# Last PEER layer: a limit on the first gathers, the norm ahead of the low parts, and six extra TensorE multiplications

## The chip, the cores and the metric

The kernel runs on the eight cores of one Trainium2 chip. Every core runs the same program on its own copy of the inputs: the first layer is computed for all 512 tokens on each core, and the last part of the second layer for 64 tokens of its own, which it returns. No core waits for another. A core has five engines that each work through their own list of instructions: TensorE (PE, matrix products), VectorE (DVE), ScalarE (ACT), GpSimd (POOL) and SyncE (SP, which only starts transfers). They wait for each other through semaphores, which the end of an instruction or of a transfer counts up.

The metric is the device time of the slowest core, in microseconds. Before the change it is 2246.15 us, the median of three runs (2245.73 to 2252.45).

## The reference, cut to what matters

The model has two residual layers, each with a mixer and a PEER feed-forward part. The change is in the last PEER part and the end of the program:

```
def peer_ffn(h, w_q, sub_keys, u_tab, v_tab):
    q = jnp.einsum('bsd,de->bse', h, w_q)....reshape(B, S, PEER_HEADS, 2, PEER_HALF)
    s = jnp.einsum('bshcd,hckd->bshck', q, sub_keys)
    top_s, top_i = lax.top_k(s, K)                      # 16 of 128 keys, for both halves
    cand = (top_s[..., 0, :, None] + top_s[..., 1, None, :]).reshape(B, S, PEER_HEADS, K * K)
    best_s, best_c = lax.top_k(cand, K)
    ids = i1 * PEER_NKEYS + i2                          # 16 experts a head and token
    g = jax.nn.softmax(best_s, axis=-1)
    ...
        act = jax.nn.gelu(jnp.einsum('btd,bthkd->bthk', xb, u_tab[idb]))
        w = gb * act
        return jnp.einsum('bthk,bthkd->btd', w, v_tab[idb])
...
h = h + peer_ffn(rmsnorm(h, ffn_norm_g[layer]), ...)
return rmsnorm(h, final_g)
```

Each token has 8 heads of 16 experts, and each expert is a row of 1024 numbers (4 KB) in `u_tab` and another in `v_tab`. Both tables have 16384 rows and stay in HBM.

## The kernel before, in words

`own_layer` does the last PEER part for the core's 64 tokens. The 128 partitions hold the 64 tokens twice: one half of the partitions works on four of the eight heads, the other half on the other four. So a core has 4 x 16 = 64 picks, and one pick is an indirect transfer (a gather) of 128 rows of 4 KB. There are 64 gathers from `u_tab` and 64 from `v_tab`, 128 in all. GpSimd issues them in the order of `Gather.order` (32 of `u`, then by turns 16 of `v` and 16 of `u`). They go to 28 slots in four pieces of memory (`own_room_a` 8, `own_room_b` 8, `own_room_c` 4, `own_room_d` 8). From gather 28 on, an issue waits until the row that lay in its slot has been used (`used`).

The stage in order:

- TensorE ends the projection of the mixer (L1105, semaphore `summed`) and transposes the 16 key blocks (L2487, `keysT`). It then waits for `normed`.
- ScalarE rounds the query weights of the first two column blocks to their high parts, in four pieces each (L2519, `w_hi`). Its square root for the norm (L2558) stands behind all eight pieces.
- VectorE makes five low parts of those weights (L2726, `split_lo`), adds the projection to the tokens (L2735), sums the squares (L2737), ends the norm by four Newton steps (L2715 to L2721) and writes the normed tokens (L2744, `normed`).
- TensorE transposes them (L2492). ScalarE and VectorE make their high and low parts (L2564, L2748). VectorE then makes the last three low parts of the weights.
- TensorE computes the queries of four column blocks: `product(0)` and `product(1)` (L2453, L2454: high and low weights), then `whole_product(2)` and `(3)` (L2460). ScalarE copies the queries out (L2529, `q_out`), TensorE transposes them (L2469 or L2471, `turn`), ScalarE places them (L2536, `place`), TensorE multiplies them by the keys (L2479, L2480, `scores`), and ScalarE copies the scores out (L2541, `scores_out`).
- VectorE picks the experts from the scores (L2622 to L2710) in three groups of heads: head 0, head 1, and heads 2 and 3 together. The first two groups release the first 32 gathers of `u` (`ids`).
- After the third group VectorE uses the gathered rows one by one: a dot product for each row of `u` (L1455), a multiply-add for each row of `v` (L1467, L1460, L1464). ScalarE does the gelu for 16 picks at a time (L1441). The final norm and the store of the result end the program.

The order of the work on each engine is the order in which the program is written; nothing reorders it. GpSimd's list in this stage is short: four small fills, then the gathers, with these waits:

```
if n in FREED:                         # gather 8 waits for product 1, gather 20 for product 3
    pool.wait_ge(S["q"], FREED[n])
if group > known:                      # the picks of this group are known
    pool.wait_ge(S["ids"], group)
```

## Time and profile before

| | us |
|---|---|
| median of three runs | 2246.15 |
| the profiled execution, its own time | 2257.87 |
| its span, first to last instruction of the slowest core (core 3) | 2256.2 |
| spans of the eight cores | 2199.4 (core 7) to 2256.2 (core 3) |
| busy in the span of core 3: TensorE / VectorE / GpSimd / ScalarE | 1801.3 / 1648.0 / 1172.6 / 761.8 |

The busy times are sums over the whole program. The stage of the change is the last 290 us of it. There the page's 40 slices (56.4 us each) show TensorE going idle and VectorE and the transfers busy:

```profile
PE   5897998889999888969999999999999978760000
DVE  3533555517999698938999988898889757746788
DMA  6321001244334599989899999999999563756994
```

Each digit is the busy share of a slice in tenths. The stage begins in the 35th slice. In the 36th and 37th (about 1974 to 2087 us) VectorE is at 7 and 4 tenths, so it waits for something; in the last three it is at 7 to 8 tenths. All times below are microseconds from the first instruction of the core in question.

### The profile page before, as it was taken

The page shows a single profiled execution, that of the slowest core. Times are in us where ns is not written, and L with a number is a line of the kernel's source. Part 1 is how long each engine was busy: PE and PEld are TensorE (multiplying, and loading weights), DVE is VectorE, ACT ScalarE, POOL GpSimd, SP SyncE. Part 2 cuts the span into 40 slices and gives each one's busy share as a digit, 9 for nine tenths or more (in the row PEclk, how much of TensorE's full clock was granted, in tenths as well). Part 3 has the DMA queues.
Part 4 walks back from the last instruction along what each step waited for, and adds up shares of the span by engine and source line. Part 5 has one row for each costly group of instructions (what it writes and reads, how often), then busy time and mean ns, then how long its engine had stood idle before and what let it go on. Part 6 is the DMA issues. An engine that isn't in the chain of part 4 may idle for free. (4 is left out here: it accounts for less than half of the span.)

```text
span 2256.2 us, 25713 instructions; the slowest of 8 cores (2199.4 to 2256.2 us)
## 1 busy us (share of the span) xinstructions
PE 1801.3 (80%) x9041; PEld 1498.9 (66%) x9041; DVE 1648.0 (73%) x2857; ACT 761.8 (34%) x1258; POOL 1172.6 (52%) x764
## 2 busy tenths in 40 slices
PE   5897998889999888969999999999999978760000
PEld 4685555679999888867777789888888856430000
DVE  3533555517999698938999988898889757746788
ACT  4143555333333344523333333333333347410000
POOL 2433533244544411047778868777777535443771
PEclk9897999999999899989999999999999989875555
DMA  6321001244334599989899999999999563756994
GB/s 111 69 68 36 1 1 29 70 159 132 133 110 124 178 288 305 284 264 321 294 318 321 325 307 309 330 332 325 319 331 326 188 175 110 220 192 225 327 329 154
DMA packets 253183, 476.10 MB, mean 211 GB/s; under 512 B 33344, under 2 KB 152640, under 8 KB 253056
## 3 DMA queue, kind: packets, MB, share of 16 engines
q1 hardware_dynamic: 197616, 272.58, 39.4%
q0 software_dynamic: 55440, 201.88, 27.0%
q8 instruction: 73, 1.20, 0.2%
q14 instruction: 54, 0.44, 0.1%
HBM read 432.34 MB, written 42.07 MB: 210 GB/s over the span
## 5 line engine op out<-in xcount | busy, mean ns | idle before, releaser
L2279 POOL TENSOR_TENSOR peer_dense_v_lo<-peer_dense_v,peer_dense_v_hi 128x1024 fp32r<-128x1024 f32 x128 | 337.8, 2640 | 253.1 <-ACT peer_dense_v_hi L2240 244.6
L2214 PE MATMUL bank<-peer_dense_v_hi,peer_dense_w_hi 128*128 128x512 f32 x768 | 311.0, 405 | 53.2 <-DVE peer_dense_w_lo L2317 47.4
L2216 PE MATMUL bank<-peer_dense_v_hi,peer_dense_w_lo 128*128 128x512 f32 x768 | 304.4, 396 | 0.0
L2215 PE MATMUL bank<-peer_dense_v_lo,peer_dense_w_hi 128*128 128x512 f32 x768 | 304.4, 396 | 0.0
L2317 DVE TENSOR_TENSOR peer_dense_w_lo<-peer_dense_w,peer_dense_w_hi 128x384 fp32r<-128x384 f32 x128 | 229.7, 1794 | 51.6 <-ACT peer_dense_w_hi L2246 49.8
L2240 ACT ACTIVATE peer_dense_v_hi<-peer_dense_v 128x1024 fp32r<-128x1024 f32 x128 | 135.8, 1061 | 324.1 <-PE bank L2216 221.2
L2214 PEld LDWEIGHTS bank<-peer_dense_v_hi,peer_dense_w_hi 128*128 128x128 f32 x768 | 146.6, 191 | 111.4 <-issue 75.9
L1467 DVE SCALAR_TENSOR_TENSOR peer_gather_acc<-peer_gather_ring,peer_gather_w,peer_gather_acc 128x1024 f32<-128x1024 f32 x126 | 199.8, 1609 | 25.2 <-DMA peer_gather_ring<-in_peer_v,peer_ids 20.0
L1434 POOL DMA_INDIRECT peer_gather_ring<-in_peer_u,peer_ids x128 | 144.4, 1128 | 128.5 <-DVE peer_gather_dots L1455 90.2
L1638 PE MATMUL bank<-peer_hn_hi,peer_pick_w_hi 128*128 128x384 f32 (+1 forms) x496 | 176.7, 356 | 11.8 <-POOL peer_pick_w_lo L1744 7.5
L1455 DVE CUSTOM_DVE_ANT_0 peer_gather_ring<-peer_gather_ring,peer_rows 128x1024 f32<-128x1024 f32 x128 | 165.5, 1306 | 21.3 <-DMA peer_gather_ring<-in_peer_u,peer_ids 17.8
L1639 PE MATMUL bank<-peer_hn_lo,peer_pick_w_hi 128*128 128x384 f32 (+1 forms) x496 | 175.0, 353 | 0.0
L1640 PE MATMUL bank<-peer_hn_hi,peer_pick_w_lo 128*128 128x384 f32 (+1 forms) x496 | 175.0, 353 | 0.0
L1434 POOL DMA_INDIRECT peer_gather_ring<-in_peer_v,peer_ids x128 | 159.2, 1244 | 26.6 <-issue 20.3
L2216 PEld LDWEIGHTS bank<-peer_dense_v_hi,peer_dense_w_lo 128*128 128x128 f32 x768 | 146.9, 191 | 32.1
L1744 POOL TENSOR_TENSOR peer_pick_w_lo<-peer_u,peer_pick_w_hi 128x1024 fp32r<-128x1024 f32 x46 | 112.4, 2446 | 105.4 <-ACT peer_pick_w_hi L1687 105.4
L2215 PEld LDWEIGHTS bank<-peer_dense_v_lo,peer_dense_w_hi 128*128 128x128 f32 x768 | 147.0, 191 | 28.0
L2203 PE MATMUL bank<-peer_hn_hi,peer_dense_u_lo 128*128 128x384 f32 x432 | 145.1, 336 | 0.0
L2201 PE MATMUL bank<-peer_hn_hi,peer_dense_u_hi 128*128 128x384 f32 x432 | 144.9, 335 | 0.0
L2202 PE MATMUL bank<-peer_hn_lo,peer_dense_u_hi 128*128 128x384 f32 x432 | 144.7, 335 | 0.0
L2246 ACT ACTIVATE peer_dense_w_hi<-peer_dense_w 128x384 fp32r<-128x384 f32 x128 | 65.9, 515 | 205.2 <-DVE peer_dense_w L2311 200.4
L1638 PEld LDWEIGHTS bank<-peer_hn_hi,peer_pick_w_hi 128*128 128x128 f32 x496 | 94.7, 191 | 17.4 <-issue 7.7
(462 smaller groups left out, 4447.4 us busy)
## 6 DMA issues: line engine op xcount, KB each, us to landing
peer_dense_v<-in_peer_v SPq DMA_DIRECT2D x64, 1024.0 KB
peer_dense_u<-in_peer_uT SPq DMA_DIRECT2D x27, 1024.0 KB
gate_matrix<-peer_gate_stage SPq DMA_DIRECT2D x12, 2048.0 KB
peer_dense_g<-gate_matrix SPq DMA_DIRECT2D x32, 768.0 KB
peer_u<-in_peer_uT SPq DMA_DIRECT2D x23, 1024.0 KB, 5.7
peer_gate_u<-in_peer_uT SPq DMA_DIRECT2D x14, 1024.0 KB
even_w_in<-in_even_w_in SPq DMA_DIRECT2D x22, 512.0 KB, 4.7
lru_w_in<-in_odd_w_in SPq DMA_DIRECT2D x20, 512.0 KB, 5.7
```

The costliest lines, as they stand in the source:

```text
L1434: pool.indirect_dma_start(self.ring[n % self.SLOTS], None, self.u_tab if side == "u" else self.v_tab, bass.IndirectOffsetOnAxis(ap=self.id ...
L1455: dve.tensor_tensor_reduce(row, row, self.rows[:, k // self.picks, :], 1.0, 0.0, ALU.mult, ALU.add, self.dots[:, k:k + 1]) \
L1467: dve.scalar_tensor_tensor(acc[:], row, w, acc[:], ALU.mult, ALU.add).then_inc(self.used, 1)
L1638: pe.matmul(o, wh, hi[:, k, tokens], start=(k == 0), stop=False)
L1639: pe.matmul(o, wh, lo[:, k, tokens], start=False, stop=False)
L1640: last = pe.matmul(o, wl, hi[:, k, tokens], start=False, stop=(k == KD - 1))
L2203: last = pe.matmul(o, ul, hi[:, k, tokens], start=False, stop=(k == KD - 1))
L2214: pe.matmul(o[:], wh, vh, start=(x == 0), stop=False)
L2215: pe.matmul(o[:], wh, vl, start=False, stop=False)
L2216: last = pe.matmul(o[:], wl, vh, start=False, stop=(x == NK - 1))
L2279: pool.tensor_tensor(v_lo[:, x % 2], v[:, x // 2 % 2, x % 2], v_hi[:, x % 2].bitcast(F32), ALU.subtract).then_inc(S["v_lo"], 1)
L2317: dve.tensor_tensor(w_lo[:, x % 2], w[:, x % 2], w_hi[:, x % 2].bitcast(F32), ALU.subtract).then_inc(S["w_lo"], 1)
```

## The change

Three edits, all in `own_layer`:

1. Gathers 4 to 27 each wait until the gather four places ahead of them has landed (`FLIGHT = 4`).
2. VectorE does the sum, the squares and the norm first. One low part stands between the mean square and the Newton steps, the other three of the first block stand behind the norm, and the four of the second block behind the low parts of the transposed tokens. Before, five came ahead of the sum.
3. TensorE multiplies the first key block by four key blocks, six times (`WARM = 6`), between the key transposes and the wait for `normed`. The results go to a bank that the next transposes overwrite.

```
@@ own_layer @@
-    EARLY = 5
+    WARM = 6
...
+    FLIGHT = 4
...
                 last.then_inc(S["keysT"], 1)
+            for _ in range(WARM):
+                pe.matmul(c.ps[7][:].rearrange("p (j k) -> p j k", j=4), O.keys[:, 0, :], O.keys[:, 0:4, :],
+                          start=True, stop=True)
             pe.wait_ge(S["normed"], 1)
...
                     known = group
+                if FLIGHT <= n < G.SLOTS:
+                    pool.wait_ge(G.landed[n - FLIGHT], 16)
                 G.issue(pool, n)
...
-            for n in range(EARLY):
-                split_lo(n // PIECES, n % PIECES)
             dve.wait_ge(c.own_landed, 16)
             dve.wait_ge(S["summed"], 1)
...
             dve.tensor_scalar(ms[:], ss[:], 1.0 / D, EPS, ALU.mult, ALU.add).then_inc(S["norm"], 1)
+            split_lo(0, 0)
             dve.wait_ge(S["root"], 2)
             newton(S["norm"], 1, slice(0, P))
...
                 .then_inc(S["normed"], 1)
+            for j in range(1, PIECES):
+                split_lo(0, j)
             for b in range(2):
                 dve.wait_ge(S["hnT_hi"], b + 1)
...
-            for n in range(EARLY, O.SPLIT * PIECES):
+            for n in range(PIECES, O.SPLIT * PIECES):
                 split_lo(n // PIECES, n % PIECES)
```

On VectorE, at the start of the stage, the list before is this; `own_w_lo_18432` and `own_w_lo_18433` are the low parts of the first and second block, `own<-bank,own` is the sum and `own_b_hn` the normed tokens:

```order
L2726 TENSOR_TENSOR own_w_lo_18432<-own_w_q_18428,own_w_hi 128x1024 x4
L2726 TENSOR_TENSOR own_w_lo_18433<-own_w_q_18429,own_w_hi 128x1024
L2735 TENSOR_TENSOR own<-bank,own 128x512 x2
L2737 ISA own_d_acc_19642,own_a_ss<-own 128x1024
L2737 ISA own_a_ss 128x1
L2740 TENSOR_SCALAR own_a_ms<-own_a_ss 128x1
L2715 RECIPROCAL own_a_r<-own_a_std 128x1
```

Now it is this, with the line numbers of the changed kernel:

```order
L2739 TENSOR_TENSOR own<-bank,own 128x512 x2
L2741 ISA own_d_acc_19642,own_a_ss<-own 128x1024
L2741 ISA own_a_ss 128x1
L2744 TENSOR_SCALAR own_a_ms<-own_a_ss 128x1
L2732 TENSOR_TENSOR own_w_lo_18432<-own_w_q_18428,own_w_hi 128x1024
L2721 RECIPROCAL own_a_r<-own_a_std 128x1
L2723 TENSOR_TENSOR own_a_r_19628<-own_a_r 128x1
L2725 SCALAR_TENSOR_TENSOR own_a_r_19628<-own_a_r_19628,own_a_ms 128x1
L2727 SCALAR_TENSOR_TENSOR own_a_r_19628<-own_a_r_19628,own_a_r 128x1
L2749 SCALAR_TENSOR_TENSOR own_b_hn<-own,own_a_r_19628,own_gain 128x1024
L2732 TENSOR_TENSOR own_w_lo_18432<-own_w_q_18428,own_w_hi 128x1024 x3
L2755 TENSOR_TENSOR own_b_hnT<-bank,own_b_hnT 128x4x64 x2
```

So the sum has nothing of this stage ahead of it, and three low parts now stand between the normed tokens and the low parts of their transposes (`own_b_hnT`), where none stood.

On GpSimd, for the gathers 16 to 27, the list before has waits at the first row of a room only; the semaphores are recycled, and the two names in brackets are here the counter of the products (`q`):

```order
L1434 DMA own_room_c<-in_peer_u,own_a_ids 128x1024 [waits peer0_dense_v_loaded1]
L1434 DMA own_room_c<-in_peer_u,own_a_ids 128x1024 x3
L1434 DMA own_room_d<-in_peer_u,own_a_ids 128x1024 [waits even_out_summed]
L1434 DMA own_room_d<-in_peer_u,own_a_ids 128x1024 x7
L1434 DMA own_room_a<-in_peer_u,own_a_ids 128x1024 [waits own_gather_used] x4
```

Now each of them also waits for the landing of the gather four ahead:

```order
L1434 DMA own_room_c<-in_peer_u,own_a_ids 128x1024 [waits own_gather_landed12,peer0_dense_v_loaded1]
L1434 DMA own_room_c<-in_peer_u,own_a_ids 128x1024 [waits own_gather_landed13]
L1434 DMA own_room_c<-in_peer_u,own_a_ids 128x1024 [waits own_gather_landed14]
L1434 DMA own_room_c<-in_peer_u,own_a_ids 128x1024 [waits own_gather_landed15]
L1434 DMA own_room_d<-in_peer_u,own_a_ids 128x1024 [waits own_gather_landed16,even_out_summed]
L1434 DMA own_room_d<-in_peer_u,own_a_ids 128x1024 [waits own_gather_landed17]
...
L1434 DMA own_room_a<-in_peer_u,own_a_ids 128x1024 [waits own_gather_used] x4
```

From gather 28 on (the last row) nothing is changed.

## Rows read from the trace of the kernel before

**Rows 1.** Spans and mean TensorE clock of cores 3 and 6.

```profile
core 3: 2256.2 us, clock 0.900
...
core 6: 2228.0 us, clock 0.909
```

**Rows 2.** Waits of VectorE, cores 3 and 7: total, times, longest.

```profile
DVE own_d_top_v L2622 <- ACT own_c_sc L2541: 44.7, 2, 36.5
...
DVE own_d_top_v L2622 <- ACT own_c_sc L2541: 12.9, 2, 7.0
```

**Rows 3.** Timeline, core 3: start, length, instruction, [idle before <- releaser].

```profile
2011.41 0.46 PE L2471 MATMUL bank<-ident,own_c_q 64*128 64x64 f32 x4
...
2023.62 0.45 ACT L2536 ACTIVATE h<-bank 128x128 f32<-128x128 f32 x2 [10.17 <-remote]
...
2025.56 0.63 PE L2480 MATMUL bank<-h 128*128 128x128 f32 x2
...
2043.69 0.38 ACT L2541 ACTIVATE own_c_sc<-bank 128x256 f32<-128x256 f32 x1 [19.63 <-remote]
...
2047.00 0.87 DVE L2622 MAX8 own_d_top_v<-own_c_sc 128x8 f32<-128x128 f32 x4 [36.48 <-ACT own_c_sc L2541]
```

**Rows 4.** Timeline, the same step on core 7.

```profile
1992.63 0.39 ACT L2541 ACTIVATE own_c_sc<-bank 128x256 f32<-128x256 f32 x1 [1.25 <-PE bank L2480]
```

**Rows 5.** Transfers of core 3: window 2000 to 2046 (40 slices), then 2012 to 2044.

```profile
GB/s 0 0 93 338 281 253 313 281 324 285 281 331 313 363 324 342 328 349 353 395 417 424 413 413 406 420 410 403 406 417 410 417 403 403 413 413 363 196 71 0
...
q0 software_dynamic: 4032, 14.68, 88.2%
...
q0 software_dynamic: 3303, 12.00, 98.9%
```

**Rows 6.** Timeline: first and last of 28 issues, first row used, core 3.

```profile
2000.87 1.00 POOL L1434 DMA_INDIRECT own_room_a<-in_peer_u,own_a_ids  x1 [24.18 <-DVE own_a_ids L2703]
...
2033.57 0.94 POOL L1434 DMA_INDIRECT own_room_d<-in_peer_u,own_a_ids  x1 [0.27 <-issue]
...
2061.68 1.23 DVE L1455 CUSTOM_DVE_ANT_0 own_room_a<-own_room_a,own_b_hn 128x1024 f32<-128x1024 f32 x1
```

**Rows 7.** Timeline: first row used on core 6, then on core 7.

```profile
2032.88 1.22 DVE L1455 CUSTOM_DVE_ANT_0 own_room_a<-own_room_a,own_b_hn 128x1024 f32<-128x1024 f32 x1
...
2009.97 1.23 DVE L1455 CUSTOM_DVE_ANT_0 own_room_a<-own_room_a,own_b_hn 128x1024 f32<-128x1024 f32 x1
```

**Rows 8.** Timeline, the norm on core 3.

```profile
1963.85 7.67 ACT L2519 ACTIVATE own_w_hi<-own_w_q 128x1024 fp32r<-128x1024 f32 x8
...
1964.93 5.76 DVE L2726 TENSOR_TENSOR own_w_lo<-own_w_q,own_w_hi 128x1024 fp32r<-128x1024 f32 x5 [12.90 <-ACT own_w_hi L2519]
...
1970.61 1.28 DVE L2735 TENSOR_TENSOR own<-bank,own 128x512 f32<-128x512 f32 x2
...
1973.38 0.20 ACT L2558 ACTIVATE own_a_std<-own_a_ms 128x1 f32<-128x1 f32 x1 [1.85 <-DVE own_a_ms L2740]
...
1974.40 1.28 DVE L2744 SCALAR_TENSOR_TENSOR own_b_hn<-own,own_a_r,own_gain 128x1024 f32<-128x1024 f32 x1
...
1978.16 0.42 DVE L2748 TENSOR_TENSOR own_b_hnT<-bank,own_b_hnT 128x256 fp32r<-128x256 f32 x1 [0.43 <-ACT own_b_hnT L2564]
```

**Rows 9.** Timeline, TensorE and the copy of the first queries, core 3.

```profile
1962.49 3.67 PE L1105 MATMUL bank<-odd_w_last,odd_yT 128*128 128x512 f32 x8 [0.30 <-PEq L1136]
...
1966.00 1.91 PE L2487 MATMUL bank<-ident,own_keys 128*128 128x128 f32 x16
...
1978.68 0.77 PE L2453 MATMUL bank<-own_w_hi,own_b_hnT 128*128 128x512 f32 x1 [0.98 <-ACT own_b_hnT L2564]
...
1985.28 0.60 ACT L2529 ACTIVATE own_c_q<-bank 128x512 f32<-128x512 f32 x1 [5.30 <-PE bank L2454]
```

**Rows 10.** Windows of core 3; the number ahead of DMA is the TensorE clock.

```profile
1980.00:1984.00 4.00, 4.00 (x11) 3.07 (x11) 1.99 (x2) 0.00 (x0) 0.00 (x0) 0.50 0.00 0
1984.00:1987.00 3.00, 2.16 (x13) 1.62 (x11) 0.00 (x0) 0.60 (x1) 0.00 (x0) 0.96 0.00 0
```

More of the change, by code:

```diff
@@ L2388, in own_layer @@
     PIECES, PIECE = 4, KD // 4
-    EARLY = 5
+    WARM = 6
     Q_BANK, QT_BANK, SC_BANK = (4, 5, 0, 1), (2, 3, 6, 7), (4, 5, 0, 1)
@@ L2423, in own_layer @@
     FREED = {8: O.SPLIT, 20: 4}
+    FLIGHT = 4
     final_gain, other = c.h[:, 0, :], c.h[:, 1, :]
@@ L2488, in _ @@
                 last.then_inc(S["keysT"], 1)
+            for _ in range(WARM):
+                pe.matmul(c.ps[7][:].rearrange("p (j k) -> p j k", j=4), O.keys[:, 0, :], O.keys[:, 0:4, :],
+                          start=True, stop=True)
             pe.wait_ge(S["normed"], 1)
@@ L2608, in _ @@
                     known = group
+                if FLIGHT <= n < G.SLOTS:
+                    pool.wait_ge(G.landed[n - FLIGHT], 16)
                 G.issue(pool, n)
@@ L2727, in split_lo @@
                                   ALU.subtract).then_inc(S["w_lo"], 1)
-            for n in range(EARLY):
-                split_lo(n // PIECES, n % PIECES)
             dve.wait_ge(c.own_landed, 16)
@@ L2740, in _ @@
             dve.tensor_scalar(ms[:], ss[:], 1.0 / D, EPS, ALU.mult, ALU.add).then_inc(S["norm"], 1)
+            split_lo(0, 0)
             dve.wait_ge(S["root"], 2)
@@ L2745, in _ @@
                 .then_inc(S["normed"], 1)
+            for j in range(1, PIECES):
+                split_lo(0, j)
             for b in range(2):
@@ L2750, in _ @@
                                   hnT[:, 4 * b:4 * b + 4, 0:OWN].bitcast(F32), ALU.subtract).then_inc(S["hnT_lo"], 1)
-            for n in range(EARLY, O.SPLIT * PIECES):
+            for n in range(PIECES, O.SPLIT * PIECES):
                 split_lo(n // PIECES, n % PIECES)
```

## The prediction

> **What bounds the kernel now.** I read the spans of the cores first. The slowest is core 3 with 2256.2 us, and core 6 has 2228.0 [rows 1]; the profiled execution as a whole is 2257.87, so 1.7 us lie outside the span. Then I read the waits of VectorE in the last stage, core by core. On core 3 the step that begins the picks of a group (L2622) waits 44.7 us in two waits, the longest 36.5; on core 7 it is 12.9 and 7.0 [rows 2]. Cores 0 to 2 look like core 3 (longest 34.1 to 36.0) and cores 4 to 6 like core 7 (6.9 to 8.2): four cores wait some 28 us more at one place.
>
> The timeline of core 3 shows the place [rows 3]. TensorE has transposed the queries of head 2 by 2011.87, but ScalarE, which has nothing else to do, starts to place them at 2023.62, after 10.17 us of idle time. TensorE multiplies at once and is done by 2026.19. ScalarE copies the scores at 2043.69, after 19.63 us idle. The releaser is given as "remote": the profile names no instruction. On core 7 ScalarE waits 1.25 us at the second step, the time that TensorE needs for it [rows 4]. So a signal from TensorE to ScalarE arrives some 12 and some 17 us late, on cores 0 to 3 alone.
>
> What goes on meanwhile is the gathers. GpSimd issues 28 from 2000.87 to 2033.57, one each 1.21 us [rows 6]. They move 14.68 MB, 12.00 of it after 2012 [rows 5]: at 0.52 MB each, 5 had come by 2012, when 10 were issued. From 2002 to 2045 that is 1.5 us each, so at the last issue about 20 had come. The backlog is 5 at the first late signal and about 8 at the end of the second.
>
> What the late signal costs: VectorE uses its first gathered row at 2061.68 on core 3, 2032.88 on core 6, 2009.97 on core 7 [rows 6, 7]. From there to the end of the span it is 194.5, 195.1 and 189.4 us. The end follows the first use at a nearly fixed distance, whatever came before. Thus a microsecond of late signal is a microsecond of the end.
>
> **The change part by part.** *The norm.* Five low parts of 1.15 us (5.76 for 5) go ahead of the sum, which starts at 1970.61 though TensorE has ended the projection by 1966.2 [rows 8, 9]. Now the sum starts there, and the mean square is ready 2.8 us later (the 1970.61 to 1973.38 of before), at 1969.0. The next limit is ScalarE: its square root stands behind eight high parts that end at 1971.52 [rows 8]. So it starts at 1971.5 instead of 1973.38, and the normed tokens are ready 1.9 us earlier, at 1973.8 instead of 1975.7. One low part fits in the gap. Three of 1.15 us follow, to 1977.3, then two low parts of the transposes of 0.42: done at 1978.2, where before the second ended at 1978.6 [rows 8]. So `product(0)` gains 0.4 us of the 1.9. The four low parts of block 1 end at 1982.8 and are wanted after `product(0)` and the scores of head 0, later than 1985: hidden.
>
> *The six multiplications.* With 128x512 f32 shapes like those of L1105 (3.67 us for 8, at full clock) they take 2.8 us, to 1970.7 after the key transposes; at half speed 5.5, to 1973.4 [rows 9]. TensorE waits for the normed tokens until 1973.8: hidden in both cases, and that is the cover of 0.4 to 3.1 us. What they can give is the clock. `product(0)` and what releases ScalarE take from 1978.68 to 1985.28 [rows 9], and the granted clock is 0.50, the 1.2 GHz level, until 1984 and 0.96 after it [rows 10]. At the 2.4 GHz level throughout, the 5.3 slow microseconds would be 2.7. So the edit gives between 0 and 2.7 us. TensorE still idles for 3 us after the extra work, where before it idled 7.8; I take 1.2. Both edits bring the first gather forward by 1.6 us (0.4 to 3.1).
>
> *The limit on gathers.* Twenty-four issues get a wait. Behind a waiting issue on GpSimd stand only more gathers. Its cost: a gather needs about 1.7 us between issue and the first bytes (issue at 2000.87, stream in the third slice of 1.15 us [rows 5, 6]), and three others with 1.5 us of transfer each are under way by then, so the stream hardly breaks. At the upper end each round of four has a gap of 1.7 us: 24 / 4 x 1.7 = 10 us on a core that transfers all the time, nothing on core 3, whose first use comes after the 28th gather has landed.
>
> Its gain is the late signal. No row shows the signal with a shallower backlog while TensorE sends it on core 3, so I bound it. Below: 0, as at the first late signal the backlog is 5 and the limit only makes it 4. Above: all of it, 36.5 - 7.0 = 29.5 us [rows 2]. In between: 10.17 us at a backlog of 5 and 19.63 at 5 to 8 is some 2 to 2.4 us a gather; with 4 that makes 8 + 9 = 17 of 29.8, a gain of 13 us. I take a gain near the upper end, 25 to 29.5, since before the first gather the same kind of signal comes at once (L2529, at the end of `product(0)` [rows 9]), and the larger delay goes with the deeper backlog.
>
> One rule of the Trainium skill speaks against it: its page "DMA: Bandwidth & Descriptors", section "Queues, rings and completion order", says that a DMA engine serves the queues in turn, packet by packet, so nothing on another queue waits behind the whole backlog. By that rule the gain is 0 and the time 2244.6. Rows 3 show a wait of 19.63 us, far over one packet, but also no transfer that the wait is for.
>
> *The sum.* Core 3: 2256.2 - 29.5 - 1.6 = 2225.1; core 6 has no late signal and goes from 2228.0 to 2226.4. The slowest is then core 6, and with 1.7 outside the execution takes 2228, 29.8 less than the profiled 2257.87. The median of the runs, 2246.15, is 11.7 below the profiled execution. If that is common to all cores, the median becomes 2216; if the late signal was only 11.7 us shorter in the timed runs, it becomes 2228. With the partial relief of 13 us it is 2246.15 - 13 - 1.6 = 2231.5. I forecast 2227.
>
> **The rivals.** (1) *The delay does not depend on how many gathers are under way*, only on there being some. For it: the first delay begins at a backlog of 5, and cores 4 to 7 run the same backlog without any. Against it: the second is longer at the deeper backlog. Time: 2246.15 - 1.6 = 2244.6, no change that can be told (I count 0.3%, 6.7 us, as the least that a measurement can tell).
> (2) *The delay belongs to the recording of the trace*, and the timed runs have none. For it: the releaser is unnamed, and the profiled execution is 11.7 us above the median. Against it: without delay core 6 would set the time at 2229.7, 16 us below the median. Time: 2244.6 too.
> (3) *The limit starves the transfers.* GpSimd must see a landing, issue and write its list before the fourth gather's room is filled again. If timed runs have little late signal, as in (2), the full gap of 10 us counts: 2246.15 + 10 - 1.6 = 2254.6, slower. It decides against the change once the gap exceeds (6.7 + 1.6) / 24 = 0.35 us for each of the 24 limited gathers. Against it: 1.5 us of transfer for each of three others covers 1.7.
> (4) *ScalarE waits for its own instructions.* The Trainium skill, page "Runtime: NRT & Kernel Launch", section "Instruction fetch mechanics", says that each engine has its instructions brought in blocks by its own DMA queue. That would make the stall a load behind gathers. Between 2012 and 2044 the transfers of core 3 are in one queue alone, that of the gathers [rows 5], so the trace speaks against it. It would give the forecast's time, so it has no share of its own.
>
> **How the numbers follow.** Forecast, with most or part of the delay gone: 0.57, from 2214 to 2236. Rivals (1) and (2): 0.18 and 0.11, both at 2244.6. A relief under 6.7 us: 0.02. Rival (3): 0.12, 2253 to 2256. So faster 0.57, same 0.31, slower 0.12. The range from 2214 to 2251 leaves out rival (3) and a little below.
>
> **What would show it.** Right: on cores 0 to 3 the idle time of L2536 and L2541 (of before) shrinks from 10 and 20 us to under 5 and 8; the longest wait of L2622 falls from 36.5 to below 20 on core 3; GpSimd's issues 5 to 27 stand about 1.5 us apart instead of 1.21; the first row is used about 30 us after the first issue on all cores. The norm is right if `hn` is written 1.9 us sooner after L2519 begins, and the clock if `product(0)` takes 4 us, not 6.6. Wrong: the same idle times of 10 and 20 us at a backlog of four (rival 1); a time unchanged with the idle gone from the trace (rival 2); idle slices in the transfers between the first and the 28th gather (rival 3).

## The result and the profile after

| | before | after |
|---|---|---|
| median of 29 runs each, us | 2253.65 | 2240.98 |
| lowest run | 2240.39 | 2229.09 |
| ratio to before | | 0.9944, 95% interval 0.9926 to 0.9963 |
| the profiled execution | 2257.87 | 2239.3 |
| span of its slowest core | 2256.2 (core 3) | 2237.6 (core 7) |

The change makes the kernel 0.56% faster, 12.6 us. The forecast was 2227 us against 2246.15, a gain of 19 us or 0.85%. The direction was right and the time lies in the range, but the gain is two thirds of the forecast. (Runs in which one half of the chip was disturbed, some of which take over 2340 us, are in the two medians, but left out of every ratio and every mean of timed runs here.)

The spans of the cores, and the trailing slices of the page, of the kernel after:

```profile
core 3: 2232.5 us, clock 0.904
...
core 6: 2224.4 us, clock 0.911
core 7: 2237.6 us, clock 0.908
```

```profile
PE   5897998889999887968999999999999879781000
...
DVE  3433555527999597937999989999988856858878
...
DMA  6220001254434599989899998999999926549996
```

Core 3 lost 23.7 us against [rows 1], core 6 lost 3.6, and core 7, the fastest before, is now the slowest. In the 36th and 37th slice VectorE stands at 5 and 8 tenths now. Before, its digits there are 4 and 6 (not 7 and 4, which is how I read them further up, one place off).

The stage, core 3, in the timeline (start, length, instruction, idle before and its releaser). L2540 places the queries of head 3, L2545 copies out scores, L2628 is the first step of the picks, L1455 the first row used:

```profile
2014.27 0.45 ACT L2540 ACTIVATE h<-bank 128x128 f32<-128x128 f32 x2
...
2015.98 0.63 PE L2481 MATMUL bank<-h 128*128 128x128 f32 x2
...
2017.81 0.38 ACT L2545 ACTIVATE own_c_sc<-bank 128x256 f32<-128x256 f32 x1 [3.09 <-PE bank L2481]
2018.22 0.87 DVE L2628 MAX8 own_d_top_v<-own_c_sc 128x8 f32<-128x128 f32 x4 [11.08 <-issue]
...
1997.75 1.00 POOL L1434 DMA_INDIRECT own_room_a<-in_peer_u,own_a_ids  x1 [22.95 <-DVE own_a_ids L2709]
...
2007.34 0.94 POOL L1434 DMA_INDIRECT own_room_a<-in_peer_u,own_a_ids  x1 [1.24 <-DMA own_room_a<-in_peer_u,own_a_ids]
...
2042.92 1.65 POOL L1434 DMA_INDIRECT own_room_d<-in_peer_u,own_a_ids  x1 [0.63 <-DMA own_room_d<-in_peer_u,own_a_ids]
...
2033.16 1.22 DVE L1455 CUSTOM_DVE_ANT_0 own_room_a<-own_room_a,own_b_hn 128x1024 f32<-128x1024 f32 x1
```

The 10.17 and 19.63 us of [rows 3] are 0 and 3.09 now, and the longest wait of the picks is 11.1 instead of 36.5. The first row is used 35.4 us after the first issue, where it was 60.8 [rows 6]. The price stands in the GpSimd rows: issues wait for landings, and the 28th comes 45.2 us after the first (2042.92 - 1997.75) instead of 32.7 [rows 6].

That price shows in the transfers of core 7, which had no late signal before. The first 60 us from about its first issue, GB/s in 40 slices of 1.5 us, first the kernel before, then after:

```profile
GB/s 0 55 311 328 320 309 347 393 421 404 410 421 399 421 407 404 423 388 415 412 391 333 303 265 279 325 276 314 333 380 399 401 377 314 317 322 259 322 322 380
...
q0 software_dynamic: 5447, 19.86, 93.5%
```

```profile
GB/s 0 8 115 298 276 322 330 366 273 336 374 287 268 273 284 380 363 311 227 347 328 350 352 232 270 265 336 344 213 273 281 330 350 311 268 257 382 380 347 341
...
q0 software_dynamic: 4640, 16.94, 85.2%
```

19.86 MB before, 16.94 after: 2.9 MB, at 0.33 MB a us nearly 9 us of transfers that must be made up later. The whole stage moves 67 MB (128 gathers of 0.52 MB).

Means over four cores, us from the first issue. "Late four" are the cores of the half of the chip with late signals in the kernel before:

| | first use, late four | first use, others | 28th issue (all) | end, late four | end, others |
|---|---|---|---|---|---|
| before | 59.6 | 30.2 | 33.8 | 249.9 | 224.3 |
| after | 32.3 | 30.3 | 47.8 | 236.1 | 230.1 |

The late four got 27.3 us at the first use but 13.8 at the end; the other four pay 5.8. What is left of a difference at the first use is on cores 2 and 3 (33.5 and 35.4 us; 30.1 and 30.0 on cores 0 and 1): over the first 15 us after the first issue TensorE has a granted clock of 0.81 on these two and of 1.00 on cores 0 and 1.

This table is one profile of each kernel. The timed runs of the kernel before, in the five sets that the ratios below use, have the spans of all cores: there the late four take 13 to 25 us more than the others in the mean, and the slowest core is one of the late four in 79 of 90 runs. So at the end of the program the late signals can hardly be worth more than 13 to 25 us, less than the 29 us by which the first uses differ.

### The profile page after: what moved, and what is told of

It reads as the page before. It is cut to its first block and busy times, and to the rows that moved or that the text cites. A ratio compares the mean times of both kernels' runs of the same rounds, so it can differ in the third digit from the quotient of the medians.

```text
span 2237.6 us, 25740 instructions; the slowest of 8 cores (2203.9 to 2237.6 us)
## 1 busy us (share of the span) xinstructions
PE 1801.0 (80%) x9053; PEld 1497.2 (67%) x9053; DVE 1651.5 (74%) x2857; ACT 762.3 (34%) x1258; POOL 1188.0 (53%) x764
## 5 line engine op out<-in xcount | busy, mean ns | idle before, releaser
L2214 PE MATMUL bank<-peer_dense_v_hi,peer_dense_w_hi 128*128 128x512 f32 x768 | 311.6, 406 | 58.4 <-DVE peer_dense_w_lo L2317 52.6
L1434 POOL DMA_INDIRECT peer_gather_ring<-in_peer_u,peer_ids x128 | 152.3, 1190 | 134.9 <-DVE peer_gather_dots L1455 98.3
L1455 DVE CUSTOM_DVE_ANT_0 peer_gather_ring<-peer_gather_ring,peer_rows 128x1024 f32<-128x1024 f32 x128 | 171.9, 1358 | 22.5 <-DMA peer_gather_ring<-in_peer_u,peer_ids 22.5
```

The lines of the kernel that those rows point to most:

```text
L1434: pool.indirect_dma_start(self.ring[n % self.SLOTS], None, self.u_tab if side == "u" else self.v_tab, bass.IndirectOffsetOnAxis(ap=self.id ...
L1455: dve.tensor_tensor_reduce(row, row, self.rows[:, k // self.picks, :], 1.0, 0.0, ALU.mult, ALU.add, self.dots[:, k:k + 1]) \
L2214: pe.matmul(o[:], wh, vh, start=(x == 0), stop=False)
```

## The experiments

Seventeen runs on four chips (the a, b and c runs on one each, the d and e runs on the fourth). Which four cores signal late is a matter of the chip: cores 0 to 3 in the profile before and on the chips of the a and c runs, 4 to 7 on those of the b, d and e runs. All ratios are to the kernel before on the same chip. In the expectations of the a and b runs, theory A is that the gathers make the signals late (A1 by the transfers that wait, A2 by the issuing on GpSimd); from the c runs on, A is that the issues lack room between them. A summary first; "room" is the mean time from issue to issue over the first 20 steps, waits for the picks included (the fills' own step, by the median, is 1.32 us in d2 and d3 and 1.44 us with the short fills), "end" the mean over all eight cores from first issue to end:

| run | room | first use, late four | end | ratio (interval) |
|---|---|---|---|---|
| before | 1.23 | 58.2 to 60.8 | 237.1 | 1 |
| after | 1.76 | 30.0 to 35.4 | 233.1 | 0.9944 (0.9926 to 0.9963) |
| a1_limit_only | 1.73 | 30.0 to 30.2 | 235.0 | 0.9941 (0.9905 to 0.9977) |
| a2_no_limit | 1.23 | 54.5 to 58.8 | 236.6 | 0.9996 (0.9965 to 1.0027) |
| a3_limit_to_12 | 1.44 | 30.1 to 50.2 | 231.1 | 0.9925 (0.9888 to 0.9962) |
| a4_flight6 | 1.57 | 33.8 to 49.9 | 230.0 | 0.9940 (0.9909 to 0.9971) |
| b1_no_warm | 1.81 | 30.0 to 40.6 | 235.0 | |
| b2_limit_to_18 | 1.75 | 30.0 to 32.8 | 233.4 | 0.9916 (0.9895 to 0.9938) |
| b3_warm12 | 1.72 | 30.0 to 30.9 | 229.1 | |
| b4_half_rows | 1.24 | 53.6 to 59.3 | (less work) | |
| c1_fill_short | 1.45 | 30.3 to 35.8 | 225.8 | 0.9922 (0.9880 to 0.9964) |
| c2_fill_long | 1.83 | 30.3 to 30.7 | 234.5 | 0.9957 (0.9908 to 1.0007) |
| d1_fill_to_18 | 1.41 | 30.1 to 47.1 | 231.6 | 0.9953 (0.9920 to 0.9985) |
| d2_fill_tiny | 1.34 | 46.0 to 56.9 | 233.3 | 0.9973 (0.9951 to 0.9996) |
| d3_fill_ahead | 1.33 | 47.9 to 58.5 | 236.0 | |
| d4_fill_before | 1.41 | 30.1 to 40.9 | 227.9 | 0.9950 (0.9919 to 0.9981) |
| e1_changed | 1.74 | 30.0 to 34.2 | 230.7 | 0.9950 (0.9893 to 1.0007) |
| e2_fill_to_22 | 1.45 | 30.2 to 34.3 | 228.2 | 0.9937 (0.9887 to 0.9986) |
| e3_fill_short | 1.45 | 30.2 to 40.8 | 228.7 | |

### Which edit does it

a1_limit_only is the kernel before with the limit and nothing else; a2_no_limit the changed kernel without it:

```
-                if FLIGHT <= n < G.SLOTS:
-                    pool.wait_ge(G.landed[n - FLIGHT], 16)
```

> The kernel before with the limit of four gathers alone. Theory A (the limit ends the late signals from TensorE to ScalarE, and costs transfer rate, since the 28th gather is issued 47.8 us after the first instead of 33.8): on cores 0 to 3 the first row is used about 30 us after the first issue instead of 60, on all cores the time from first issue to the end is 233 us, the ratio to before is 0.994 to 0.996. Theory B (the earlier norm and the extra multiplications bring the gain): the first use stays at 58 to 60 us on cores 0 to 3 and the ratio is 1.000.

> The changed kernel without the limit. Theory A: the late signals are back on cores 0 to 3 (first use near 60 us after the first issue), the 28 issues take 33.8 us, and the ratio to before is 0.999 to 1.001, as ids come only 0.2 us earlier in the mean. Theory B: the time is that of the changed kernel, ratio 0.994.

The limit alone has the whole gain (0.9941), the norm and the multiplications without it have none that can be seen (0.9996, first use at 54.5 to 58.8 us on the late four as before). In the timed runs, too: the mean span of the late four is 2249.4 us in the kernel before and 2235.9 with the limit alone, that of the other four 2231.2 and 2236.4. So 13.5 us are gained there and 5 lost here. The gain comes back on the other chips: 17.8 us with b2_limit_to_18, 14.6 with e1_changed, and 12.9 with c1_fill_short, which has no limit. The loss does not: there the other four take 1.0, 3.6 and 2.0 us less than in the kernel before.

In the profile of a1_limit_only the other four use their first row at 34.2 to 34.6 us. No signal is late there; the granted clock of TensorE after the first issue is 0.81 on these four and 1.00 on the late four.

### How much of the limit is needed

a3_limit_to_12 and b2_limit_to_18 end the limit at gather 12 and 18 (`if FLIGHT <= n < 12`), a4_flight6 allows six (`FLIGHT = 6`).

> The changed kernel with the limit of four for gathers 4 to 11 alone. The last scores are out about 14 us after the first issue, before gather 12 at 1.77 us each, so theory A says: no late signal, first use at 30 us on all cores; transfers back at 330 GB/s after about 20 us; first issue to end 224 to 228 us instead of 233; ratio 0.990 to 0.992. Rival: later signals of the stage (those of VectorE and ScalarE in the use of the rows) need the limit too, and the time is that of the changed kernel, 0.994, or worse.

> The changed kernel with six gathers under way instead of four. Theory A: the backlog of 6 leaves the transfers at full rate (28 issues in 38 to 42 us), but part of the late signal returns on cores 0 to 3, as the first late signal before came at a backlog of 5: first use 35 to 50 us after the first issue there; ratio 0.994 to 0.998. If the late signal has a threshold above six, the first use stays at 30 us, and the ratio is 0.990 to 0.992.

> The changed kernel with the limit of four for gathers 4 to 17 alone. With the limit to gather 11 (a3), the first use on core 2 came 50 us after the first issue: there VectorE waited 6.8 and 4.1 us for its own signals in the third group of picks, after the limit had ended. Theory A: all signals until the end of the picks, about 30 us after the first issue, need the limit, and gather 18 is issued about then. So the first use is at 30 us on all cores, first issue to end 225 to 230 us in the mean against 233 with the full limit, ratio to before 0.989 to 0.993. Rival: the end of the limit brings late signals in the use of the rows that cost as much as the transfers gain; the ratio stays at 0.994.

Six under way bring late signals back in part (33.8 to 49.9 us); four up to gather 12 bring three of the late four to 30.1 to 36.4. On the fourth, core 2, the signals turn late once the limit has ended, and this time they are VectorE's own, one instruction of its picks waiting for another (timeline):

```profile
2016.22 0.88 DVE L2628 MAX8 own_d_top_v<-own_c_sc 128x8 f32<-128x128 f32 x4 [12.35 <-issue]
2024.28 0.09 DVE L2641 MATCH_VALUE_LOAD own_a_top_i<-own_d_top_v,own_e_left 128x8 f32 x1 [4.07 <-issue]
...
2035.48 0.45 DVE L2656 MAX8 own_d_best<-own_e_cand 128x8 f32<-128x112 f32 x2 [6.76 <-remote]
```

So it is no matter of TensorE alone: signals of VectorE can be late on those four cores too while GpSimd issues. Signals of ScalarE are not among the late ones. On core 3 of the kernel before, ScalarE has placed the queries of head 2 at 2024.07, after its own late signal [rows 3], and TensorE starts at once:

```profile
2024.12 0.80 PE L2479 MATMUL bank<-h 128*128 128x128 f32 x2 [12.24 <-issue]
```

So it is each time that TensorE or VectorE waits for it in this stretch, on all eight cores of all 19 profiles: 0.05 us from the placing to TensorE, at most 0.10 us from the copy of the scores to VectorE.

Two expectations were missed in part: a3_limit_to_12 was to have no late signal and an end of 224 to 228 us (measured 231.1), and b2_limit_to_18, whose first use came as expected, an end of 225 to 230 (measured 233.4, that of the full limit). None of the three ratios is apart from that of the changed kernel.

### The norm and the multiplications

b1_no_warm sets `WARM = 0`, b3_warm12 `WARM = 12`.

> The changed kernel without the six multiplications. If they keep TensorE's clock up, the first ids come later without them: 35.0 us or more after the first high part in the mean of the cores instead of 34.1 to 34.8. If it is the earlier norm alone, they come at 34.1 to 34.8 here too.

> The changed kernel with twelve multiplications instead of six, which last until the normed tokens are there. If the idle time left behind the six is what lets the clock fall, product 0 now ends at full clock on all cores: first queries out 18.6 us after the first high part on all cores (18.6 to 20.8 with six), first ids at 32 to 33 us. If the two halves of the norm and transposes still let it fall, the values stay between 33 and 36 us.

From ScalarE's first high part to the first copy of the queries it takes 21.0 us before, 19.9 after, 20.1 without the multiplications and 20.2 with twelve: six give nothing that can be seen. Twelve do keep the clock up, as these rows of core 3 show, from the start of `product(0)` to the copy:

```profile
1970.33 0.47 PE L2454 MATMUL bank<-own_w_hi,own_b_hnT 128*128 128x512 f32 x1 [0.98 <-ACT own_b_hnT L2568]
...
1974.36 0.60 ACT L2533 ACTIVATE own_c_q<-bank 128x512 f32<-128x512 f32 x1 [2.73 <-PE bank L2455]
```

`product(0)` takes 4.0 us on all eight cores, at a granted clock of 1.00 (the 2.4 GHz level), where it takes 5.6 to 6.7 without any (b1_no_warm, means of 0.57 to 0.71). But TensorE is not free when the normed tokens come, so the low parts of the transposes and the start of `product(0)` are 2.2 us later, and that takes the 2 us back. The first queries were expected at 18.6 us and the first ids at 32 to 33; they came at 20.2 and 34.2. What the norm and the six bring together is seen where VectorE writes the first ids: 34.4 us after the first high part on the mean of the 13 profiles with both, 35.2 in the four with neither, 0.8 us. In the one profile without the six it is 34.2, so the 0.8 are the norm's as far as can be seen.

### Is it the transfers that wait?

b4_half_rows is the kernel before, but the first 28 gathers fetch rows of 2 KB and their dot products use those halves; half of each such product is left out.

```
+        if n < self.HALF:
+            table, slot = table.rearrange("n (a d) -> (n a) d", a=2), slot[:, 0:512]
         pool.indirect_dma_start(slot, None, table,
```

> The kernel before, with the first 28 gathers fetching 2 KB instead of 4 KB a row (half the data, other rows of the table, and the dot products of these 28 over 512 numbers), so that part of the computation is left out. GpSimd issues at the old rate, one each 1.21 us. Theory A1 (the transfers under way delay the signals): no backlog builds, as each gather needs 0.8 us, and cores 0 to 3 have no late signal: first use 30 us after the first issue. Theory A2 (GpSimd's back to back issues or lists delay them, and the limit helps because it spaces them): the late signals stay, first use at 45 us or more on cores 0 to 3.

Core 5: the last issue, ScalarE's placing and two copies of scores, and the transfers from 1990 to 2060 in slices of 1.75 us:

```profile
2038.80 0.95 POOL L1438 DMA_INDIRECT own_room_d<-in_peer_u,own_a_ids  x1 [0.27 <-issue]
...
2024.95 0.45 ACT L2542 ACTIVATE h<-bank 128x128 f32<-128x128 f32 x2 [6.75 <-issue]
2044.60 0.38 ACT L2547 ACTIVATE own_c_sc<-bank 128x256 f32<-128x256 f32 x1 [19.20 <-remote]
```

```profile
GB/s 0 0 0 9 5 0 0 0 0 0 180 190 234 192 248 197 234 199 222 211 204 234 208 150 246 265 199 227 206 150 0 0 0 0 0 199 101 0 5 0
```

At 0.26 MB each and some 205 GB/s a transfer takes about as long as the 1.21 us between issues: nothing piles up, and the transfers end 3 us after the last issue. The idle time before the signal is 19.20 us here and was 19.63 on core 3 of the kernel before, and the first use is at 53.6 to 59.3 us as before. So the transfers that wait are not the cause (A1 falls). On this core the signal comes 5.8 us after the last issue; on the four late cores of the kernel before the same copy came 4.8 to 10.1 us after it.

Nor is it the number of gathers under way. It can be counted on the other four cores, where the trace has the landings: with half rows a gather lands 3.8 to 4.6 us after its issue (median of a core), and over the issues from 4 to 27 some 4 are under way on the mean, as many as the limit allows; with the short fills of the next section it is 6.6 to 8.2 us and 5 to 6. The half rows have fewer under way and the full delay.

### Room between issues

c1_fill_short has no limit. Instead GpSimd fills a part of the slot ahead of each issue from 1 to 27 and waits for its own fill; c2_fill_long fills 512 elements instead of 128.

```
-                if FLIGHT <= n < G.SLOTS:
-                    pool.wait_ge(G.landed[n - FLIGHT], 16)
+                if n == 1:
+                    pool.wait_ge(S["spare"], 1)
+                if 0 < n < G.SLOTS:
+                    pool.memset(G.ring[n][:, 0:128], 0.0).then_inc(S["cleared"], 1)
+                    pool.wait_ge(S["cleared"], n + 1)
```

> The changed kernel without the landing waits; instead GpSimd fills 128 elements of the slot ahead of each of the issues 1 to 27 (0.2 us by the length of the other fills, about 1.5 us from issue to issue instead of 1.21). Theory A (the late signals come from issues that follow each other without a gap, whatever the transfers have behind them): a small gap helps in part, first use 30 to 45 us after the first issue on the late four cores, and the transfers lose next to nothing: first issue to end about 228 us on the mean of the cores, ratio to the kernel before 0.985 to 0.992. Rival B (it is the number of gathers not yet landed that counts): at 1.5 us an issue and 1.5 us a transfer only some three to five are under way, so it gives the same 30 to 45. Rival C (GpSimd has to be idle in a wait; being busy with something else does not help): first use 53 to 60 us on the late four cores, as without a limit, ratio 0.997 to 1.003.

> As the kernel with the short fill, but with 512 elements filled (0.53 us, about 1.85 us from issue to issue, the mean spacing of the changed kernel is 1.77). Theory A: no or few late signals, first use 30 to 36 us after the first issue on all cores; the transfers are as slow as in the changed kernel, since the spacing is the same: first issue to end 232 to 235 us, ratio 0.992 to 0.996. Rival C: first use 53 to 60 us on the late four cores, ratio above 1.000. If the cost of the changed kernel's limit lies in the latency of its landing waits and not in the spacing, first issue to end falls to 228 us or less here.

c1_fill_short, core 0 (one of the late four), timeline: issues 1.44 us apart with the fill between, and both copies of scores:

```profile
1988.69 1.00 POOL L1434 DMA_INDIRECT own_room_a<-in_peer_u,own_a_ids  x1 [22.74 <-DVE own_a_ids L2712]
1989.74 0.20 POOL L2616 MEMSET own_room_a<- 128x128 f32 x1
1990.21 0.94 POOL L1434 DMA_INDIRECT own_room_a<-in_peer_u,own_a_ids  x1 [0.27 <-POOL own_room_a L2616]
1991.14 0.23 POOL L2616 MEMSET own_room_a<- 128x128 f32 x1
1991.65 0.95 POOL L1434 DMA_INDIRECT own_room_a<-in_peer_u,own_a_ids  x1 [0.27 <-POOL own_room_a L2616]
...
2001.51 0.39 ACT L2545 ACTIVATE own_c_sc<-bank 128x256 f32<-128x256 f32 x1 [1.25 <-PE bank L2481]
...
2003.59 0.38 ACT L2545 ACTIVATE own_c_sc<-bank 128x256 f32<-128x256 f32 x1 [1.25 <-issue]
...
2019.01 1.22 DVE L1455 CUSTOM_DVE_ANT_0 own_room_a<-own_room_a,own_b_hn 128x1024 f32<-128x1024 f32 x1
```

No issue waits for a landing, and on this core the signals come at once (1.25 us, as in [rows 4]); cores 1 and 3 still use their first row 2 to 6 us late. The end is 225.8 us after the first issue on the mean of eight cores, as on the four undisturbed cores of the kernel before (224.3). c2_fill_long spaces the issues as widely as the limit, waits for no landing either, and has the limit's end: 234.5 against 233.1. So what the limit costs is its spacing, not the wait as such (c1 and c2 ran on one chip; the limit's own end differs by 2.4 us between two chips, 230.7 in e1_changed).

d2_fill_tiny fills one element (1.32 us apart, still a wait that holds GpSimd up). d3_fill_ahead fills 128 elements of the slot after, so that the wait is over when GpSimd comes to it (1.32 us as well, as the fill overlaps).

> As the kernel with the short fill ahead of issues 1 to 27, but one element wide (0.10 us): about 1.31 us from issue to issue, with the same blocking wait on GpSimd for its own fill. If the blocking wait alone is enough: first use 30 to 33 us on all cores, 28th issue at 36 to 40, first issue to end 222 to 226, ratio 0.987 to 0.993. If the room between issues counts: in between, first use 35 to 58 us on the late four cores, ratio 0.993 to 1.000.

> The same fills and spacing as the short fill, but each fill is of the slot after next, so that GpSimd's wait for a fill is always over when it comes to it and never blocks. If the spacing counts: first use 30 to 36 us on all cores. If the blocking wait counts: first use 53 to 60 us on the late four cores, as without any limit.

```profile
1989.85 1.00 POOL L1434 DMA_INDIRECT own_room_a<-in_peer_u,own_a_ids  x1 [22.49 <-DVE own_a_ids L2712]
1990.89 0.10 POOL L2616 MEMSET own_room_a<- 128x1 f32 x1
1991.26 0.94 POOL L1434 DMA_INDIRECT own_room_a<-in_peer_u,own_a_ids  x1 [0.27 <-POOL own_room_a L2616]
...
2009.72 0.38 ACT L2545 ACTIVATE own_c_sc<-bank 128x256 f32<-128x256 f32 x1 [6.95 <-remote]
...
2030.86 0.38 ACT L2545 ACTIVATE own_c_sc<-bank 128x256 f32<-128x256 f32 x1 [15.55 <-remote]
```

These are rows of core 5 of d2_fill_tiny: it does wait for each fill, and its signals are late by 6.95 and 15.55 us. With or without a wait that blocks, 1.32 us give 46.0 to 58.5 us on all eight late cores of the two runs. I had expected 30 to 36 of the fills ahead if spacing counts, since I took their spacing for 1.44; at the 1.32 they have, it is spacing that fits both. That 1.44 us would help without any wait on GpSimd is not shown, since every fill of that length was waited for. The order is by room: 1.23 us, 53.6 to 60.8; 1.32, 46.0 to 58.5; 1.44 to the end of the picks, 30.2 to 40.8; 1.7 and more, 30.0 to 35.4, with one core of b1_no_warm at 40.6.

The mean room is not the whole of it. a4_flight6 has 1.57 us and still 33.8 to 49.9, for its steps are uneven: on cores 1 and 2, at 46.2 and 49.9, 15 of the first 20 steps are under 1.3 us; on cores 0 and 3, at 33.8 and 35.7, 7 of them are.

### What the limit costs, and a better version

d1_fill_to_18 and e2_fill_to_22 stop the fills at gather 18 and 22; d4_fill_before puts the fills up to 18 into the kernel before. e1_changed and e3_fill_short repeat the changed kernel and c1_fill_short on one chip.

> The changed kernel with the short fill (128 elements, 1.44 us from issue to issue) in place of the landing waits, and only ahead of issues 1 to 17; the rest follow without a gap. If the cost of every limit so far is that issues after the first dot products take 1.8 us instead of 0.94, this kernel has nearly all 28 issued before them (28th about 36 to 39 us after the first) and pays nothing: first use 30 to 31 us after the first issue on most cores, first issue to end 222 to 226 us on the mean, ratio to the kernel before 0.987 to 0.993. Rival: once the fills end VectorE's own signals come late, as on core 2 of the kernel whose limit ends at issue 12: then one or two of the late four cores use their first row 40 us or more after the first issue, and the ratio is 0.992 to 0.996.

> The kernel before with nothing but the short fill ahead of issues 1 to 17: neither the norm's new order nor the six multiplications. First use as in the kernel d1 beside it. What the two edits are worth is the difference between the two: by the milestones so far the queries of head 0 come 1.1 us sooner and the first gather 0.2 to 1.2 us sooner, so 0.0002 to 0.0008 in the ratio, which the two intervals will hardly tell apart; by the prediction it was 1.6 us, 0.0007.

> The changed kernel once more, so that it stands beside the two others on one chip. Ratio to the kernel before 0.992 to 0.997 (0.9944 so far); first issue to end about 233 us on the mean of the cores.

> The changed kernel with the short fill ahead of issues 1 to 21 in place of the landing waits. Issue 21 falls 30 us after the first, when the last picks are known and the first row is used. If late signals need issues without room while picks are still made, none is left: first use 30 to 33 us on all cores (with fills up to issue 17 two cores had 38 and 47), first issue to end 224 to 229 us, ratio 0.988 to 0.994. Rival: the signals of the late four cores come late all the same, since the queue behind GpSimd is nearly full at 1.44 us an issue: one or two cores at 36 us or more and a ratio as that of the changed kernel.

> The kernel with the short fill ahead of issues 1 to 27 once more, beside the changed kernel on one chip. If the 7 us by which its first issue to end was shorter than the changed kernel's (225.8 against 233.1) are its own and not the chip's: ratio 0.002 to 0.004 below that of the changed kernel. Otherwise the two are equal within 0.001.

Fills that stop at 18 let late signals back on two of the late four (47.1 and 37.8 us), since picks are still made then; this is the rival of that expectation, and its own 222 to 226 us to the end became 231.6. Stopped at 22, when the picks end, all but one core is at 30.2 to 31.0 (the other 34.3). With fills up to 27 one core was at 40.8 on the same chip, so this is no sure sign that 22 is enough. d4 against d1 was to give the norm and the multiplications by themselves: 0.9950 and 0.9953 cannot be told apart. On one chip the mean end is 230.7 for the changed kernel, 228.2 and 228.7 for the fills: 2 us less, where 7 lay between c1_fill_short and the changed kernel on two chips. The ratios, 0.9950 (whose interval reaches 1.0007) and 0.9937, do not tell the two apart, and the repeated short fill has no interval. So fills in place of the limit look some 2 to 7 us better and are shown better by no ratio. No kernel here is shown to beat the changed one.

One reason why late issues are dear shows on core 4 of c1_fill_short, as VectorE begins its dot products at 2023.96:

```profile
2022.90 0.94 POOL L1434 DMA_INDIRECT own_room_d<-in_peer_u,own_a_ids  x1 [0.27 <-POOL own_room_d L2616]
...
2024.33 1.66 POOL L1434 DMA_INDIRECT own_room_d<-in_peer_u,own_a_ids  x1 [0.27 <-POOL own_room_d L2616]
...
2026.48 1.81 POOL L1434 DMA_INDIRECT own_room_d<-in_peer_u,own_a_ids  x1 [0.27 <-POOL own_room_d L2616]
```

From here on to the 28th, each issue on this core takes 1.66 to 1.81 us instead of 0.94. The Trainium skill, page "Trainium Architecture — The Big Picture", section "What this means for kernel authors", says that VectorE and GpSimd share a port pair to the on-chip memory, and that it is an exclusive lock. The long issues fit that: without a row in use beside them, the longest of this kernel takes 1.36 us. But beside dot products many take 0.94 all the same (19 of the 53 on this core over its whole stage are under 1.2 us, 46 of 59 on core 1), and no run here took the port away.

## Why the prediction was right or wrong

In short: the late signal went as forecast. What failed is the step from there to the end of the program, which was taken one for one and at no cost of the limit.

- **The late signal is due to the early gathers and goes with the limit: right.** First use on the late four at 30.0 to 35.4 us, 27.3 sooner on the mean, inside the 25 to 29.5 forecast (which was taken near an upper end that no row then supported); on core 3 the idle times and the longest wait are under the bounds given. The rival that the recording makes the delay is against the ratio and the core spans of timed runs.
- **That it depends on how many gathers are under way: wrong in mechanism.** "The larger delay goes with the deeper backlog" was read from two waits of one core. Half rows, with no transfers piled up and fewer gathers under way, keep the delay; 0.2 us of room between issues takes nearly all of it away with no limit. The limit helps since it spaces the issues. The rule of the Trainium skill that I held against the change ("DMA: Bandwidth & Descriptors", "Queues, rings and completion order": the queues are served in turn) agrees with the half rows, where the last transfer had landed 2.5 us before the signal came; the gain of 0 that I drew from it does not follow. Rival (1) gave 2244.6 by a like thought and lost: the depth of four was enough to space the issues.
- **The cost of the limit: a step of the sum that failed.** It stood at 0 ("the stream hardly breaks"), with 10 us as the upper end and "nothing on core 3". Four under way landed 6 to 7 us after their issue on core 7, so the issues went 1.77 us apart instead of 1.5, and beside dot products many of the late ones took 1.6 to 2.0 us each. In the profiles the four undisturbed cores pay 5.8 us; the late four end at 236.1 where 224.3 shows what a core without late signals and without a limit takes, 11.8 us. The size is not settled: in the timed runs the other four lose 5.2 us with the limit alone and 5.7 with the wide fills, but are 1.0 and 3.6 us faster than before in b2_limit_to_18 and e1_changed.
- **"A microsecond of late signal is a microsecond of the end": wrong, and the step that all runs bear out.** The sum took off 29.5 us for the signal. The first use came 27.3 us sooner and the end 13.8, and in the timed runs the late four gain 13.5, 17.8 and 14.6 us (a1_limit_only, b2_limit_to_18, e1_changed). The distance from first use to end was 190.3 us on the late four, 194.1 on the others, and seemed fixed from the three cores that were read (over all eight it was 184.3 to 198.4). It is 203.8 and 199.9 now. While the signal was late, the transfers ran on until all 28 slots were full: on the late four 14.7 MB were there at the first use, about 8.7 are now. The other 52.4 and 58.4 of 67.1 MB took 170.0 and 187.2 us from first use to last landing, 0.31 MB a us both times. So the end fits the megabytes; that they are the cause is argued, as no run changed them alone. It is not the whole account either: on cores 1 and 3 of the kernel before, core 3 being the slowest, the last row landed 24.8 and 29.9 us before the end and VectorE still had rows to work through, where it is 13.3 us on the other six.
- **The slowest core.** Core 3: 2256.2 - 20.5 (first issue to end, 255.3 to 234.8) - 3.1 (its first issue came that much earlier) = 2232.6, measured 2232.5, forecast 2225.1. The forecast took core 6 for the slowest, at 2226.4. It was core 7 at 2237.6, which issued its first gather at 2008.1, where it was at 1979.8 before. Nothing of the change moves that: on all chips the cores come to this stage 15 to 48 us apart, and the slowest of eight is the late one of those. In the timed runs of the kernel before it is nearly always one of the late four; which one, and which core it is once the late signal is gone, one profile's list of cores does not say.
- **The norm: right in its first half.** `hn` 1.9 us sooner on every core (10.5 to 8.6 us after the first high part). The queries then came 1.1 sooner; 0.4 was forecast, since the low parts of the transposes were done 0.8 and not 0.4 sooner.
- **The multiplications: the term of 1.2 measured about 0.** They were recorded as twelve, not six, and took 5.32 us on six cores, 6.48 on cores 2 and 3:

```profile
1968.96 6.48 PE L2491 MATMUL bank<-own_keys 128*128 128x512 f32 x12
...
1972.52 1.28 DVE L2749 SCALAR_TENSOR_TENSOR own_b_hn<-own,own_a_r,own_gain 128x1024 f32<-128x1024 f32 x1
1973.72 3.49 DVE L2732 TENSOR_TENSOR own_w_lo<-own_w_q,own_w_hi 128x1024 fp32r<-128x1024 f32 x3
...
1975.26 1.22 PE L2496 MATMUL bank<-ident,own_b_hn 128*128 128x128 f32 x8
...
1977.97 0.52 PE L2454 MATMUL bank<-own_w_hi,own_b_hnT 128*128 128x512 f32 x1 [1.49 <-issue]
...
1982.53 0.60 ACT L2533 ACTIVATE own_c_q<-bank 128x512 f32<-128x512 f32 x1 [3.26 <-PE bank L2455]
```

  On core 3 the tokens are there at 1973.80 and their transposes start at 1975.26: the cover of 0.4 to 3.1 us was gone. That cost nothing: with the six and without them (b1_no_warm), `product(0)` starts 14.04 us after the first high part on every core. It then took 4.6 us on cores 2 and 3, at a granted clock of 0.81, which had not fallen since the multiplications, instead of the 6.6 of [rows 9]. On the other six cores TensorE idled some 3 us ahead of it and the clock fell all the same, to 0.50 on core 0: 5.3 to 6.8 us. The mean is 5.9 us with the six and 6.0 without, and over the 13 profiles that have them and the norm the first queries come 20.0 us after the first high part, 20.1 without. Both edits together brought the first gather forward by 0.8 us, not 1.6.
- **Rival (3), the starved transfers, was half of the truth.** It had the mechanism and a price up to 10 us, but only where the late signal is absent. It and the forecast both happened: 27 us of relief at the first use, and fewer megabytes by then on the late four, fewer in the first 60 us on core 7. How much of the difference between 27.3 and 13.8 us is the limit's doing is open, as c1_fill_short, without a limit, gains no more on the late four in the timed runs (12.9 us).

## What to carry to other kernels

Where a signal arrives late with no transfer behind it, vary the spacing of what GpSimd issues before its depth: 0.2 us of room between indirect transfers did here nearly what a limit of four did, and left the transfers more of their rate. A stage that ends by its transfers is better priced in megabytes landed at a given time than in the time of the first use; a stall that the transfers run through is worth less than it looks, and whatever slows them is worth more. And where the time is that of the slowest of eight cores, take means over the cores of each kind from several profiles rather than one core's rows.

## What the hardware showed that I had not expected

- On the four cores of one half of the chip, and there alone, signals of TensorE to ScalarE, of VectorE to ScalarE and of VectorE to itself come up to 18 us late while GpSimd issues indirect transfers 1.21 us apart; those of ScalarE came within 0.10 us in every profile. Which half it is differs from chip to chip. At 1.32 us it is nearly as bad, at 1.44 nearly gone. What in the chip holds the signals back is open: rows name no releaser, and only spacing, row size and limit were varied.
- The delay outlasts the issues: on core 5 with half rows the signal came 5.8 us after the last one, 2.5 us after the last transfer of that stretch.
- An indirect issue takes 0.94 us alone and, beside VectorE's dot products, either that or more, up to 2.0. On core 4 of the short fills that made 2.3 us from issue to issue, more than the 1.5 us that its transfer takes.
- The granted clock after a wait shows in `product(0)`. On core 0 of the changed kernel TensorE idles 3.0 us ahead of it, and the clock is 0.50 for most of its 6.7 us. With twelve multiplications, which end only when the tokens are there, it idles 1.0 us, and the clock is 1.00 for all of its 4.0 us.
